# Gate products of the last six tile pairs of a hybrid decoder layer as seven block products instead of eight

### What is the reference?

```python
z = x @ w_in                                   # 8 * 512 mixer columns, then 4 * 1024 gate columns
...
gate_parts = jnp.split(gates, N_BRANCH, axis=-1)
branches = (y_a, y_b, y_c, y_d)
merged = jax.nn.sigmoid(gate_parts[0]) * (branches[0] @ w_branch[0])
for n in range(1, N_BRANCH):
    merged = merged + jax.nn.sigmoid(gate_parts[n]) * (branches[n] @ w_branch[n])
x = layer_norm(ALPHA * x + merged @ w_out, ln1_g, ln1_b)
f = (jax.nn.silu(x @ w_ff_gate) * (x @ w_ff_up)) @ w_ff_down
x = layer_norm(ALPHA * x + f, ln2_g, ln2_b)
```

### Which lines change?

Branch 2 from its third pair on, and all of branch 3, compute their two gate tiles together. The 1,024 x 256 weights and the 1,024 x 544 input are cut into two by two blocks, and seven products of sums of blocks (each 4 x 3 matmuls of 272 columns) replace eight. Per pair VectorE makes four differences of weight blocks (`gt_two`, `gt_third`, `gt_fourth`) and three residues (`gt_low`), ScalarE three high parts (`gt_high`), copies of three partial products (`g_kept_*`) and the sigmoids in three pieces, VectorE the three closing additions. Once, during the first two pairs of branch 2 and the first pair of the new form, VectorE sums input blocks (`g_sum_*`, ten operations and four residues) and ScalarE makes their high parts. The four units of a pair now come in the order gate, gate, branch, branch, and GpSimd's `lo` of the second gate unit waits for the fourth weight difference. The sums, kept products and split `merged` get places in memory of buffers that are done; `wx_hi` and `wx_lo` move, and ScalarE waits for the end of the branch stage before it writes `wx_hi`.

```diff
+            def gate_quad(q, i, xs, branch_ready):              # TensorE
+                u, g = i * 4 + (U_MIX + 16 * q), quad_of(q, i)
+                ...
+                bank_a, bank_b, bank_c = main[:, 0, 0:HALF], aux[:, 1, 0:HALF], main[:, 1, 0:HALF]
+                ...
+                pe.wait_ge(w_lo_ready, u + 1)
+                pe.wait_ge(tile_out[0], t2_)
+                multiply(bank_a, *left, 0, block_x(0, 0), first=True).then_inc(gp1_done, 1)
+                pe.wait_ge(gt_lo_ready, g * 3 + 1)
+                multiply(bank_c, *sums_[0], 0, sum_g(0), first=True).then_inc(gp5_done, 1)
+                pe.wait_ge(gt_lo_ready, g * 3 + 2)
+                pe.wait_ge(g_kept_1_ready, g + 1)
+                multiply(bank_a, *sums_[1], 0, sum_g(1)).then_inc(gp6_done, 1)
+                multiply(bank_b, *left, KH, block_x(KH, 0), first=True).then_inc(unit_done, 1)
+                pe.wait_ge(w_lo_ready, u + 2)
+                pe.wait_ge(g_kept_5_ready, g + 1)
+                multiply(bank_c, *right, KH, sum_g(2)).then_inc(gp3_done, 1)
+                pe.wait_ge(g_kept_2_ready, g + 1)
+                multiply(bank_a, *right, 0, sum_g(3)).then_inc(unit_done, 1)
+                pe.wait_ge(tile_out[1], t2_)
+                pe.wait_ge(branch_ready, KW)
+                unit(u + 2, 2, xs, 1)
+                pe.wait_ge(gt_lo_ready, g * 3 + 3)
+                pe.wait_ge(gc22_ready, g + 1)
+                multiply(bank_a, *sums_[2], 0, block_x(KH, 1)).then_inc(gp4_done, 1)
+                unit(u + 3, 3, xs, aslot(1))
...
+            def gate_quad(q, i, last=False):                    # VectorE
+                ...
+                if first:
+                    g_sum_3()
+                    gt_low(0, 2)
                 if q == 2:
+                    branch_norm(i)
+                if first:
+                    g_sum_low(3)
+                if not last:
+                    gt_two(g + 1, u + 4)
+                    gt_third(g + 1)
+                ...
+                ve.tensor_tensor(sig[0][:, 0:HALF], aux[:, 1, 0:HALF], g_kept_1[:, :], ALU.add)\
+                  .then_inc(gc11_ready, 1)
+                if not last:
+                    gt_low(g + 1, 0)
+                ...
+                ve.tensor_tensor(sig[1][:, 0:HALF], main[:, 1, 0:HALF], g_kept_2[:, :], ALU.add)\
+                  .then_inc(gc12_ready, 1)
+                ...
+                ve.tensor_tensor(sig[1][:, HALF:NT], main[:, 0, 0:HALF], g_kept_5[:, :], ALU.add)\
+                  .then_inc(gc22_ready, 1)
+                if q == 2:
+                    branch_out(i)
+                if not last:
+                    gt_fourth(g + 1)
+                    gt_low(g + 1, 1)
+                product(q, i, 0, quad=True)
+                if not last:
+                    gt_low(g + 1, 2)
+                product(q, i, 1, quad=True)
...
+            branch_norm(0)                                      # VectorE, the first two pairs of branch 2
+            g_add(0, g_part(x_hi, 0, 1), g_part(x_hi, KH_, 1), ALU.add)
+            product(2, 0, 0)
+            g_add(0, g_sum[:, 0, :, :], g_part(x_lo, 0, 1), ALU.add)
+            g_add(0, g_sum[:, 0, :, :], g_part(x_lo, KH_, 1), ALU.add, done=True)
+            branch_out(0)
+            product(2, 0, 1)
+            g_sum_2()
+            branch_norm(1)
+            gt_two(0, U_MIX + 40)
+            gt_third(0)
+            g_sum_low(0)
+            product(2, 1, 0)
+            g_sum_4()
+            branch_out(1)
+            g_sum_low(1)
+            gt_low(0, 0)
+            product(2, 1, 1)
+            gt_fourth(0)
+            gt_low(0, 1)
+            g_sum_low(2)
...
+            def gate_quad(q, i, last=False):                    # ScalarE
+                ...
+                    act.wait_ge(done, g + 1)
+                    ...
+                    act.activation(kept[:, :], main[:, bank, 0:HALF], ACT.Copy).then_inc(out, 1)
+                    if first and done is gp1_done:
+                        g_sum_high(3)
...
                 if m < RING:
                     act.wait_ge(raw_landed[m], ((U_OUT + RING) // RING) * 16 + 16)
+                    act.wait_ge(unit_done, U_OUT)
                     act.activation(wx_hi[m][:, :, :], raw[m][:, :, :], ACT.Copy).then_inc(w_hi_ready, 1)
```

More of the change, by code:

```diff
@@ L54 @@
 QUADS = KF - 2
+GATE_QUADS = 6
 U_DOWN = U_FF + 4
@@ L178, in build @@
         packed = at("packed", [P, 400], F32, at_u)
-        prod = at("prod", [P, NT], F32, at_sm + 3 * CH + 128)
+        prod = at("prod", [P, NT], F32, at_v)
+        g_kept_1, g_kept_2, g_kept_5 = (at(n, [P, HALF], F32, at_v + CH + j * HALF * 4) for j, n in enumerate(
+            ("g_kept_1", "g_kept_2", "g_kept_5")))
+        assert CH + 3 * HALF * 4 <= 4 * KW * B * (30 + POOL_BUF)
+        xm_hi = at("xm_hi", [P, KD, NT], F32R, at_r + 4 * KW * CH)
+        xm_lo = at("xm_lo", [P, KD, NT], F32R, at_r + 8 * KW * CH)
+        g_sum_hi = at("g_sum_hi", [P, 4, KD // 2, HALF], F32R, at_r + 2 * KW * CH)
+        g_sum = at("g_sum", [P, 4, KD // 2, HALF], F32, at_r + 6 * KW * CH)
+        g_sum_lo = at("g_sum_lo", [P, 4, KD // 2, HALF], F32R, at_r + 6 * KW * CH)
+        GB = KD // 2 * P * 4
+        gt = [at(f"gt{j}", [P, KD // 2, P], F32, at_u + j * GB) for j in range(3)]
+        gt_lo = [at(f"gt_lo{j}", [P, KD // 2, P], F32R, at_u + j * GB) for j in range(3)]
+        gt_hi = [at(f"gt_hi{j}", [P, KD // 2, P], F32R, o)
+                 for j, o in enumerate((at_u + 3 * GB, at_s, at_s + GB))]
+        assert 4 * GB <= 4 * CH and 2 * GB <= 2 * CH and 10 * KW * CH <= at_sig - at_r
         Y_D, Y_C, Y_A = y
@@ L185, in build @@
         h_rows = at("h_rows", [1 + B, W], F32, at_u + 4 * CH)
-        wx_hi = [at(f"wx_hi{s}", [P, 8, P], F32R, at_r + 6 * KW * CH + 4096 * s) for s in range(RING)]
-        wx_lo = [at(f"wx_lo{s}", [P, 8, P], F32R, at_r + 6 * KW * CH + 4096 * (RING + s)) for s in range(RING)]
-        assert 2 * RING * 4096 <= 3 * KW * CH + 3 * CH + 128
+        wx_hi = [at(f"wx_hi{s}", [P, 8, P], F32R, at_r + 2 * KW * CH + 4096 * s) for s in range(RING)]
+        wx_lo = [at(f"wx_lo{s}", [P, 8, P], F32R, at_r + 6 * KW * CH + 4096 * s) for s in range(RING)]
+        assert RING * 4096 <= 2 * KW * CH
         rsq0, rsq1, acc_r, acc_q, mean_h, tmp_h = (
@@ L448, in _, with gate_cols, branch_cols @@
                 unit(8 * (KW - 1) + idx, idx % RING, in_col(idx, KW - 1))
+            def gate_cols(n, i, mm):
+                return w_in[:, :, ds(i * (2 * P) + (GATE_COL + D * n + P * mm), P)]
+            def branch_cols(n, i, mm):
+                return w_br[:, n * KW:(n + 1) * KW, ds(i * (2 * P) + P * mm, P)]
             for q, n in enumerate(BRANCH_ORDER):
[L451 to L456, removed]
+                pairs_ = (4, 4, 2, 0)[q]
+                if pairs_:
+                    with sp.Fori(1, pairs_ + 1) as i_1:
+                        i = i_1 - 1
+                        for mm in range(2):
+                            u = i * 4 + (U_MIX + 16 * q + 2 * mm)
+                            unit(u, 2 * mm, gate_cols(n, i, mm))
+                            unit(u + 1, 2 * mm + 1, branch_cols(n, i, mm))
+                if pairs_ < 4:
+                    with sp.Fori(pairs_ + 1, 5) as i_1:
+                        i = i_1 - 1
+                        u = i * 4 + (U_MIX + 16 * q)
+                        unit(u, 0, gate_cols(n, i, 0), more=1)
+                        unit(u + 1, 1, gate_cols(n, i, 1))
+                        unit(u + 2, 2, branch_cols(n, i, 0))
+                        unit(u + 3, 3, branch_cols(n, i, 1))
             sp.wait_ge(h_copied, 1)
@@ L778, in side, with g_sum_high, gt_high @@
                                        bias=miscT[:, c, b:b + 1]).then_inc(side_out, 1)
+            def g_sum_high(j):
+                act.wait_ge(g_sum_ready, j + 1)
+                act.activation(g_sum_hi[:, j, :, :], g_sum[:, j, :, :], ACT.Copy).then_inc(g_sum_hi_ready, 1)
+            def gt_high(g, j):
+                act.wait_ge((gt1_ready, gt2_ready, gt4_ready)[j], g + 1)
+                if not (isinstance(g, int) and g == 0):
+                    act.wait_ge((gp5_done, gp6_done, gp4_done)[j], g)
+                act.activation(gt_hi[j][:, :, :], gt[j][:, :, :], ACT.Copy).then_inc(gt_hi_ready, 1)
@@ new lines, in bias_gate @@
+            def bias_gate(i):
+                act.wait_ge(bnorm_ready, i + 1)
+                act.activation(S[3][:, :], S[2][:, :], ACT.Sigmoid).then_inc(bsig_ready, 1)
+            def gate_quad(q, i, last=False):
+                u, g = i * 4 + (U_MIX + 16 * q), quad_of(q, i)
+                first = isinstance(g, int) and g == 0
+                for done, kept, bank, out, free in (
+                        (gp1_done, g_kept_1, 0, g_kept_1_ready, gc11_ready),
+                        (gp5_done, g_kept_5, 1, g_kept_5_ready, gc22_ready),
+                        (gp6_done, g_kept_2, 0, g_kept_2_ready, gc12_ready)):
+                    act.wait_ge(done, g + 1)
```

(208 more changed lines are left out.)

49 lines of the change are left out of this document (35 added, 14 removed).

### Where does the old version spend its time?

The page is one execution under the profiler, slowest core; times in us unless marked ns, Lnnn a source line. Parts: engine busy times, 40 slices in busy tenths (PEclk is TensorE's granted clock), DMA queues, the critical chain, the costliest instruction groups (busy, mean ns, idle before and its releaser), DMA issues.

```text
span 976.7 us, 18914 instructions
## 1 busy us (share of the span) xinstructions
PE 937.5 (96%) x7382; PEld 932.4 (95%) x7382; DVE 612.2 (63%) x929; ACT 380.1 (39%) x593; POOL 368.5 (38%) x286
## 2 busy tenths in 40 slices
PE   6979999999999999999999999999999999999993
PEld 6979999999999999999999998999999999999992
DVE  2796979795302898543344689977878778321216
ACT  3423232324636333333222446555455457222211
POOL 3735565647354454444345453000000003433413
PEclk9989999999999999999999999999999999999996
DMA  8523232322322323322334230433433433432202
GB/s 240 152 63 96 86 95 86 86 65 75 97 66 66 98 66 96 97 84 78 97 101 125 66 87 1 130 87 98 117 86 89 125 86 101 139 93 86 60 1 92
DMA packets 166658, 89.35 MB, mean 91 GB/s; under 512 B 4634, under 2 KB 164674, under 8 KB 166609
## 3 DMA queue, kind: packets, MB, share of 16 engines
q1 hardware_dynamic: 164377, 87.75, 31.3%
q10 hardware_dynamic: 2232, 0.92, 0.4%
HBM read 85.49 MB, written 3.17 MB: 91 GB/s over the span
## 4 chain that ended last, share of the span: by engine, by line
PE 82%; DVE 13%; SPq 2%; issue 1%; ACT 1%; DMA 1%; DVEq 0%
PE main L1079 52%; PE main L1313 18%; PE main L1229 4%; PE aux L1313 3%; DVE aux L1547 2%; PE aux L1079 2%; PE aux L1065 1%; SPq L429 1%; DVE x_sum L1901 1%; DMA ln_tok<-in_ln_b 1%; DVE merged L1770 1%; DVE merged L1725 1%; DVE main L1722 0%; DVE glu_pad L1558 0%; DVE aux L1528 0%
## 5 line engine op out<-in xcount | busy, mean ns | idle before, releaser
L532 POOL TENSOR_TENSOR w_lo<-raw,w_hi 128x1024 fp32r<-128x1024 f32 (+1 forms) x128 | 280.6, 2196 | 554.6 <-ACT w_hi L654 552.5
L1079 PE MATMUL main<-x_hi,w_lo 128*128 128x272 f32 x1024 | 213.5, 290 | 6.5 <-DVE dch_pad L1572 5.0
L1079 PE MATMUL main<-x_hi,w_hi 128*128 128x272 f32 x1024 | 212.9, 289 | 0.0
L1079 PE MATMUL main<-x_lo,w_hi 128*128 128x272 f32 x1024 | 212.1, 289 | 0.0
L654 ACT ACTIVATE w_hi<-raw 128x1024 fp32r<-128x1024 f32 x128 | 135.2, 1058 | 146.2 <-PE main L1079 139.8
L1079 PEld LDWEIGHTS main<-x_hi,w_lo 128*128 128x128 f32 x1024 | 161.9, 189 | 7.2 <-POOL w_lo L532 5.2
L1079 PEld LDWEIGHTS main<-x_lo,w_hi 128*128 128x128 f32 x1024 | 161.8, 190 | 0.0
L1079 PEld LDWEIGHTS main<-x_hi,w_hi 128*128 128x128 f32 x1024 | 160.8, 190 | 0.0
L1079 PE MATMUL main<-y,w_hi 128*128 128x272 f32 x512 | 84.6, 287 | 0.0
L1547 DVE SCALAR_TENSOR_TENSOR aux<-glu_pad,miscT,aux 128x512 f32<-128x512 f32 x112 | 75.2, 751 | 0.0
L1079 PEld LDWEIGHTS main<-y,w_hi 128*128 128x128 f32 x512 | 72.1, 188 | 0.0
(11 more groups left out here) (366 smaller groups left out, 2128.4 us busy)
## 6 DMA issues: line engine op xcount, KB each, us to landing
raw<-in_w_in SPq DMA_DIRECT2D x64, 512.0 KB, 4.1
raw<-in_w_ff_gate SPq DMA_DIRECT2D x22, 512.0 KB, 4.0
raw<-in_w_ff_up SPq DMA_DIRECT2D x22, 512.0 KB, 5.0
raw<-in_w_branch SPq DMA_DIRECT2D x32, 256.0 KB, 3.5
raw<-in_w_ff_down SPq DMA_DIRECT2D x16, 512.0 KB, 4.0
raw<-in_w_out SPq DMA_DIRECT2D x8, 512.0 KB, 3.9
raw<-in_w_ff_down SPq DMA_DIRECT2D x8, 384.0 KB, 3.4
x_tok<-in_x_prompt SPq DMA_DIRECT2D x4, 512.0 KB, 6.4
```

The source lines that it names most:

```text
L532: pool.tensor_tensor(w_lo[s][:, 0:n, :], raw[s][:, 0:n, :], w_hi[s][:, 0:n, :].bitcast(F32), ALU.subtract).then_inc(w_lo_ready, 1)
L1079: mm = pe.matmul(ps[:, h, :], w[s][:, k, :], x[:, h * HALF:(h + 1) * HALF], start=(first and k == 0 and j == 0), stop=(last and k == n - 1 ...
```

### How fast was the old version?

| what | value |
|---|---|
| median of 3 runs | 979.53 us (978.2 to 979.75) |
| profiled execution: own time / span of the trace | 978.52 us / 976.7 us |
| TensorE busy, share of the span | 937.5 us, 96% |
| VectorE / ScalarE / GpSimd busy | 612.2 / 380.1 / 368.5 us |
| mean granted TensorE clock | 0.987 of full speed |
| 390 to 515 us (branch stage): TensorE / VectorE / ScalarE / GpSimd busy | 125.0 / 54.1 / 39.4 / 55.3 us of 125 |

### Faster or slower?

The kernel now needs 1.4% more time.

The changed kernel takes 991.95 us (median of 4 runs, 989.74 to 995.48) against 978.87 us for the kernel before (978.2 to 979.75): a ratio of 1.0143, 95% interval 1.0109 to 1.0176. It is slower by about 13 us, although TensorE has 72 matmuls less. The profiled execution took 989.95 us, its span is 987.9 us.

A forecast was written before the change was run, and what follows sets the result against it. The prediction took TensorE to set the time where the change acts: 979.5 - 9.0 (products) + 8.1 (first new pair) + 1.5 (end) = 980.1 us, forecast as 980.5 us for slower VectorE beside GpSimd; range 977.0 to 984.5 us.

The forecast's parts named there:

- Products removed, 9.0 us: Six new tile pairs on TensorE: 12 of 144 matmuls go from each, saving 1.5 us a pair, 9.0 us in all.
- Steady pairs without a stall: New pairs once running: VectorE needs some 14 of 16.5 us, leaving less than 1 us to spare, so no stall counted.
- First new pair, 8.1 us of loss forecast: First seven-product pair: its last sum is wanted at 43.5 us but ends near 51.6 us, so TensorE loses about 8.1 us.
- the price of VectorE's queue: VectorE before the first new pair's last sum: free at 18.0 us, then 32.1 us of operations, about 33.6 us with waits.
- Last pair, 1.5 us: End of last pair: first product with split lasts 3.9 us, second starts late, costing 1.5 us with the sigmoid wait.
- The allowance of 0.4 us for GpSimd: VectorE operations beside GpSimd run longer (1.60 against 0.72 us for 544 columns), so 980.1 us was raised to 980.5 us.

### Why was the prediction wrong?

The forecast was 980.5 us, the measured time 991.95 us. The main cause of the 13 us that the change costs is that VectorE gets its new work done too late in two places, ahead of the first new pair's last products and ahead of the output projection, and that it is late mostly because GpSimd's operations stretch VectorE's beside them. With GpSimd's residues cut to an eighth or a quarter of their width in this stage, nothing else changed, the changed kernel took 974.9 us instead of 992.0 us, and the same cut in the kernel before changed nothing (ratio 1.0006).

**Products removed, 9.0 us: right.** The forecast took 72 matmuls at 0.125 us. The five new pairs after the first took 16.6 us each against 18.0 us in the old form, with no wait of TensorE. With three of the four input sums left out and GpSimd's residues cut down, the kernel was 7.9 us shorter from branch 2 on, with 1.3 us of new waits.

**Steady pairs without a stall: right.** The forecast reckoned less than 1 us to spare for VectorE in each of them and counted no stall; none came.

**First new pair, 8.1 us of loss forecast: right mechanism, wrong size.** The forecast had TensorE wait for VectorE's residue of the last input sum. The pair took 30.6 us, 14.1 us more than 16.5, and two more waits, of 2.2 us in all, came in the two old pairs ahead of it. The step that failed is the price of VectorE's queue: "VectorE is free of the first pair at 18.0 us", then 33.6 us of work, the last sum's residue done at 51.6 us. In the changed kernel VectorE began the second product of the branch's first pair 22.9 us after the start of branch 2 (399.58 less 376.64) and ended the last residue at 58.7 us (435.32 less 376.64). So 4.9 of the 7.1 us were there when the queue began, and 2.2 us came in it. With GpSimd's residues cut the same two points came at 18.3 us, there after a wait for TensorE, and at 48.7 us, and the first new pair lost 5.8 us. So the list of operations was right, and 33.6 us for them somewhat much without GpSimd (30.4 us) and too little with it (35.7 us). The prices of the wide operations were taken where GpSimd does nothing: the feed-forward rows that gave 1.29 us and 0.69 us lie behind 600 us, where GpSimd is idle and VectorE makes the weight residues itself.

**Last pair, 1.5 us: wrong size, same reason.** The first product with its split was reckoned at 3.9 us from a pair in the middle of the branch. It took 7.1 us (526.82 to 533.93 us), because GpSimd makes three residues in a row just there. TensorE waited 5.4 us against 0.9 us. With the last pair alone put back into the old form that wait was 0.9 us again, and the trace was 5.3 us shorter. The trace of the kernel before had a nearer row: there the split of the very last product, beside GpSimd's residues as well, brings that product to 7.0 us (525.67 to 532.68 us).

```profile
527.41 2.43 DVE L1509 CAST y<-merged  x1
...
529.97 2.71 DVE L1510 TENSOR_TENSOR y<-merged,y  x1
```

**TensorE's clock: not forecast.** After its waits TensorE ran at half clock three times (granted clock 0.50): 24 matmuls in 5.2 us and 24 in 5.5 us, where 3.0 us is usual, and the start of the output projection in 13.7 us against 11.15 us. That is 7.3 us. By the traces the first of the three delays nothing, since the product behind it starts 56.3 us after the start of branch 2 with or without the lower clock. With unread matmuls put into the waits the clock stayed at full and the trace was 5.2 us shorter; the medians (990.4 against 992.0 us) do not resolve this.

**The allowance of 0.4 us for GpSimd** was the real error. The forecast had seen an operation of 544 columns take 1.60 us where 0.72 us is usual, and rightly named GpSimd (0.78 us with GpSimd's residues cut in the kernel before); but it priced this at 0.4 us in all. Measured, the last sum's residue came 10.0 us later than with GpSimd's residues cut (58.7 against 48.7 us after the start of branch 2). Of these, 6.4 us were there when the third sum's residue began (45.4 against 39.0 us), beside GpSimd's ordinary residues, which the kernel before has too, but there VectorE is busy for 21.5 of 36.2 us and in the changed kernel for 37.3 of 38.7 us. The other 3.6 us came with what the change does to GpSimd's order: the new wait for the fourth weight difference holds GpSimd idle for 15 us and releases three residues at the very time when VectorE makes the last sums, 3.44 us for one that takes 1.29 us alone.

The balance of the trace: -9.0 us for the products, +15.5 us of waits (16.4 less the 0.9 us of the kernel before), +7.3 us of lower clock make +13.8 us; +15.6 us were found. The rest of 1.8 us is not assigned. The cut of GpSimd's residues removes most of the waits and all of the lower clock at once, so the two cannot be added up as separate causes.

The Trainium skill bears on this in "SBUF — State Buffer", section "Who interferes with whom": a VectorE instruction with two inputs in SBUF contends with a GpSimd instruction that reads SBUF, for a shared port pair that is an exclusive lock. The trace agrees: 1.8 us in the mean for sums of two SBUF inputs against 1.32 us with GpSimd's residues cut, 0.72 us either way for the product with an input in PSUM, and stretched operations that end 0.59 us behind the end of GpSimd's (407.20 against 406.61 us, 533.93 against 533.34 us).

### What carries over to other kernels?

Take the duration of an added VectorE operation from a row of the stage where it will run, with the same neighbour busy; a row from a stage in which GpSimd idles gave 1.29 us here for what took 1.8 us in the mean. An engine that costs nothing while its neighbour has time to spare can cost much once the neighbour is full. Look also at what a new wait does to an engine that is off the path: here GpSimd's work came in one piece when it was released, on the very operations that the path needed. A scheme that pays off per pair should be reckoned with its first and last pair apart, since six pairs with 1.5 us each had no room for 14 us at the start.

### What did the runs show of the hardware?

A residue of 1,088 columns on VectorE took 1.29 us alone and 3.44 us beside GpSimd, whose three residues there took 7.23 us; a cast of 544 columns took 0.45 us and, beside GpSimd, 2.49 us. At a granted clock of 0.50 a matmul of 272 columns took 0.226 us instead of 0.125 us; this followed waits of 2.4 and 2.2 us close together (TensorE busy 3.7 of 8.2 us), of 4.2 us and of 5.4 us, while in the run with GpSimd's residues cut, waits of 3.9 us in two parts (1.3 and 2.6 us) and of 0.8 us in one pair left the clock at 1.00.
